# Moving one row tile between two weight halves and reordering norms in a decoder layer

**Profiler page.** One profiled execution on the slowest core, in us unless ns is written; L12 is line 12 of the kernel. 1 busy time (PEld: TensorE's weight loads), 2 busy tenths in 40 slices (PEclk: granted clock), 3 DMA queues, 4 the chain that ended last, 5 costly groups with the idle time before them and its releaser, 6 DMA issues.

```text
span 935.1 us, 15427 instructions; the slowest of 8 cores (928.3 to 935.1 us)
## 1 busy us (share of the span) xinstructions
PE 909.6 (97%) x5187; PEld 465.3 (50%) x5187; DVE 383.5 (41%) x641; ACT 306.8 (33%) x539; POOL 266.6 (29%) x289
## 2 busy tenths in 40 slices
PE   7989999999999999999999999999999999999996
PEld 3556554445555555544455444554445544455442
DVE  3686765233322222249422443224432244322575
ACT  4446766873222222223333001330013300133233
POOL 3143326234433333335333001330013310133112
PEclk9999999999999999999999999999999999999998
DMA  8765369013672221196720404004040050310233
GB/s 171 191 156 187 91 120 180 2 28 64 194 123 46 46 46 15 32 260 123 111 60 1 90 1 79 12 1 91 1 72 19 1 91 1 67 25 1 86 144 154
DMA packets 34778, 74.39 MB, mean 80 GB/s; under 512 B 19966, under 2 KB 20989, under 8 KB 31246
## 3 DMA queue, kind: packets, MB, share of 16 engines
q0 software_dynamic: 7056, 39.85, 23.3%
q1 hardware_dynamic: 27356, 33.27, 11.7%
q10 hardware_dynamic: 290, 0.30, 0.1%
HBM read 94.49 MB, written 10.22 MB: 112 GB/s over the span
## 4 chain that ended last, share of the span: by engine, by line
PE 94%; DVE 2%; ACT 1%; issue 1%; DMA 1%; POOL 0%; POOLq 0%; DVEq 0%; SPq 0%; ACTq 0%
PE bank L352 92%; PE bank L355 1%; DVE X L370 1%; DMA X<-x 1%; ACT L358 1%; ACT X L358 0%; DVE X L367 0%; POOL stats L361 0%; DVE stats L587 0%; DVE hT L370 0%; ACT CC L358 0%; ACT fA L358 0%; DVE X L376 0%; DVE fW L376 0%; DVE X L361 0%
## 5 line engine op out<-in xcount | busy, mean ns | idle before, releaser
L352 PE MATMUL bank<-hT,slot 128*128 128x436 bf16 (+3 forms) x2480 | 469.7, 349 | 1.7 <-ACT X L358 1.1
L352 PEld LDWEIGHTS bank<-hT,slot 128*128 128x128 bf16 x2480 | 239.7, 98 | 215.8 <-issue 7.6
L352 PE MATMUL bank<-slot,CR 128*128 128x512 bf16 (+1 forms) x1384 | 296.3, 377 | 0.0
L358 ACT ACTIVATE fA<-bank 128x436 f32<-128x436 f32 (+2 forms) x215 | 115.5, 544 | 329.0 <-PE bank L352 310.3
L352 PEld LDWEIGHTS bank<-slot,CR 128*128 128x128 bf16 x1384 | 135.4, 98 | 160.0
L370 DVE SCALAR_TENSOR_TENSOR X<-bank,stats,X 128x512 f32<-128x512 f32 (+1 forms) x137 | 102.2, 746 | 117.9 <-PE bank L352 117.9
L358 ACT ACTIVATE fW<-bank 128x436 f32<-128x436 f32 (+2 forms) x103 | 54.8, 534 | 167.0 <-PE bank L352 164.0
L361 POOL TENSOR_TENSOR CR<-fA 128x436 bf16<-128x436 f32 (+1 forms) x69 | 67.5, 980 | 106.6 <-ACT fA L358 102.3
L361 DVE TENSOR_TENSOR CR<-fA 128x436 bf16<-128x436 f32 (+1 forms) x51 | 32.8, 646 | 114.4 <-ACT fA L358 114.4
L361 DVE TENSOR_TENSOR fA<-bank,fA 128x436 f32<-128x436 f32 (+1 forms) x77 | 42.8, 603 | 82.0 <-PE bank L352 81.9
L159 POOL DMA_DIRECT2D slot<-wpk x33 | 18.6, 564 | 176.6 <-PE bank L352 168.4
(11 more groups left out here) (100 smaller groups left out, 473.0 us busy)
## 6 DMA issues: line engine op xcount, KB each, us to landing
slot<-wpk POOLq DMA_DIRECT2D x27, 1024.0 KB, 11.3
X<-x SPq DMA_DIRECT2D x26, 512.0 KB, 10.3
y<-hT SPq DMA_DIRECT2D x16, 512.0 KB, 2.6
X<-x POOLq DMA_DIRECT2D x8, 512.0 KB, 14.3
slot<-wpk POOLq DMA_DIRECT2D x6, 512.0 KB, 14.2
CR<-ck POOLq DMA_DIRECT2D x4, 512.0 KB, 9.1
CR<-cv POOLq DMA_DIRECT2D x4, 512.0 KB, 11.7
CR<-mem SPq DMA_DIRECT2D x2, 512.0 KB, 11.5
```

What stands on the lines that cost most here:

```text
L352: s.op("pe", lambda e: e.matmul(out, lhsT=lhsT, rhs=rhs, start=start, stop=stop), R_, W_)
L358: s.op("act", lambda e: e.activation(out=out, in_=in_, func=func, **kw), R_, W_)
```

**Timings so far.**

| what | before |
|---|---|
| time, median of 3 runs (lowest to highest) | 937.36 us (937.21 to 937.78) |
| the profiled execution's own time | 936.64 us |
| its span, on the slowest core | 935.1 us |
| TensorE matmul (PE) busy | 909.6 us, 97% |
| VectorE (DVE) busy | 383.5 us, 41% |
| ScalarE (ACT) busy | 306.8 us, 33% |
| GpSimd (POOL) busy | 266.6 us, 29% |
| chain that ended last, by engine | PE 94%, DVE 2%, ACT 1%, issue 1%, DMA 1% |

**Task.**

```python
h = rmsnorm(x)
u, v, p, q, gate_logits = split(h @ w_in)       # widths 512, 512, 256, 256, 3*1024
a = gelu(u) * (tril(W_s[g]) @ LN(gelu(v)) + b_s[g])   # per 128-token chunk, 4 groups
b = scale * groupwise_linear(mean_trailing_w(p) - p)  # windows 2, 4, 8, 16
c = cross_attention(q, K, V of rmsnorm(mem))          # 4 heads, 256 memory tokens
merged = sig(g_A)*P_A(a) + sig(g_B)*P_B(b) + sig(g_C)*P_C(c);  x += merged @ w_o
x += relu(rmsnorm(x) @ w_up)**2 @ w_down
y = rmsnorm(x)
```

**Patch.** The first half of each weight load may be followed by another DMA (`mid`), and row tile 4 is issued between the halves of u. The halves of v are issued once tile 0 has landed, not tile 1. The second half of the gain row and four warm-up matmuls are placed after the first `norm_b`. Rows 8 to 11 are issued by SyncE's queue. Squares, inverse roots and scalings of tiles 5 to 11 change places with projections, the outputs of v (`vout`) and `setup_ops`; the keys are computed before the values in `KV`; the pooling windows of block 2 (`WIN(2)`) stand before its `vout`.

```diff
--- before.py
+++ after.py
@@ -409,12 +409,14 @@
             sl = slot_of[nm]
             s.dma("pool", [(slots[sl][:, :], wpk[CH[nm]])], writes=slot_b[sl], owner=slot_b[sl][0], after=after)
 
-        def load_halves(expect, after=()):
+        def load_halves(expect, after=(), mid=None):
             nm = order[ld["n"]]
             assert nm == expect, (nm, expect)
             ld["n"] += 1
             sl = slot_of[nm]
             for a in range(2):
+                if a and mid is not None:
+                    mid()
                 s.dma("pool", [(slots[sl][:, a * 2048:(a + 1) * 2048], wpk[CH[nm]][:, a * 2048:(a + 1) * 2048])],
                       writes=[slot_b[sl][a]], owner=slot_b[sl][a], after=after)
 
@@ -485,10 +487,12 @@
         norm_load(2, xrow(2))
         norm_load(3, xrow(3))
         ACT(tiny[:], onef[0:1, 0:8], AF.Square, [onef_b], [tiny_b])
-        for n in range(2):
+        def gain_row(n):
             bk, bk_b = pb()
             MM(bk[:, :], onef[:], grow[:, n * 512:(n + 1) * 512], True, True, grow_b + [onef_b], [bk_b])
             CP("dve", gb[:, n * 512:(n + 1) * 512], bk[:, :], [bk_b], [gb_b])
+
+        gain_row(0)
 
         def warm(n):
             bk, bk_b = pb()
@@ -853,6 +857,14 @@
 
         def KV():
             w, wb = W("kv", 8)
+            f, f_b = tW()
+            for hp in range(2):
+                bk, bk_b = pb()
+                for k in range(8):
+                    MM(bk[:, 0:256], w[:, k, hp * 128:(hp + 1) * 128], hmT[:, k, :], k == 0, k == 7, hmT_b + [wb], [bk_b])
+                CP("dve", f[:, hp * 256:(hp + 1) * 256], bk[:, 0:256], [bk_b], [f_b])
+            CP("act", kT_p[:].rearrange("p h m -> p (h m)"), f[:], [f_b], [kT_b])
+            s.dma("sp", [(mkT, f[:])], reads=[f_b], owner=f_b)
             for t in range(2):
                 bk, bk_b = pb()
                 for k in range(8):
@@ -861,14 +873,6 @@
                 CP("dve", f[:, 0:256], bk[:, 0:256], [bk_b], [f_b])
                 CP("act", v_p[:, t, :], f[:, 0:256], [f_b], [vp_b])
                 s.dma("sp", [(mv[t * 128:(t + 1) * 128, :], f[:, 0:256])], reads=[f_b], owner=f_b)
-            f, f_b = tW()
-            for hp in range(2):
-                bk, bk_b = pb()
-                for k in range(8):
-                    MM(bk[:, 0:256], w[:, k, hp * 128:(hp + 1) * 128], hmT[:, k, :], k == 0, k == 7, hmT_b + [wb], [bk_b])
-                CP("dve", f[:, hp * 256:(hp + 1) * 256], bk[:, 0:256], [bk_b], [f_b])
-            CP("act", kT_p[:].rearrange("p h m -> p (h m)"), f[:], [f_b], [kT_b])
-            s.dma("sp", [(mkT, f[:])], reads=[f_b], owner=f_b)
 
         def WPO(m):
             wm, wb = slots[slot_of["mrg%d" % m]], slot_b[slot_of["mrg%d" % m]]
@@ -890,10 +894,11 @@
             norm_c(t, gb[:], gb_b)
 
         vmm, vfin, vout, vpart = V(BT[0])
-        warm(4)
-        load_halves("v", after=[xst_b[1]])
+        load_halves("v", after=[xst_b[0]])
         ns = [norm_a([i]) for i in range(4)]
         norm_b(*ns[0])
+        gain_row(1)
+        warm(4)
         norm_b(*ns[1])
         N(0)
         N(1)
@@ -902,7 +907,7 @@
         warm(2)
         norm_b(*ns[2])
         norm_b(*ns[3])
-        load_halves("u")
+        load_halves("u", mid=lambda: load_x(BT[1][0:1], queue="pool"))
         T(1, "act")
         warm(1)
         N(2)
@@ -913,7 +918,7 @@
         T(3)
         vpart(2, 0)
         vpart(3, 0)
-        load_x(BT[1], queue="pool")
+        load_x(BT[1][1:4], queue="pool")
         s.dma("sp", [(bnd[:, B_CUR:B_SC], cb[:, B_CUR:B_SC])], writes=[bnd_b], owner=bnd_b, after=[slot_b[0][0]])
         s.dma("sp", [(cstt[:], cst)], writes=[cst_b], owner=cst_b)
         setup_loads([xst_b[0]])
@@ -936,52 +941,54 @@
         us = [U(0, 0, parts=(1,))]
         N(4)
         us.append(U(0, 1, parts=(1,)))
-        N(5)
         T(4)
         norm_b(*norm_a([6]))
+        N(5)
         us.append(U(0, 2, parts=(1,)))
         us.append(U(0, 3, parts=(1,)))
+        n7 = norm_a([7])
         N(6)
-        T(5, "act")
-        norm_b(*norm_a([7]))
+        norm_b(*n7)
         vmm, vfin, vout, vpart = V(BT[1])
         vmm(0)
+        T(5, "act")
+        P(4)
         N(7)
+        vmm(1)
+        T(6)
+        P(5)
         setup_ops(0)
-        T(6)
-        P(4)
-        vmm(1)
         T(7)
-        load_x(BT[2], queue="pool")
+        load_x(BT[2])
         load_next("kv")
-        P(5)
         setup_mm()
         nx = BT[2]
-        na = norm_new(4)
+        na, nb = norm_new(2), norm_new(2)
         MIX(0, 0, *us[0], tmp=tM)
+        norm_sq(na, 8)
         vmm(2)
         MIX(0, 1, *us[1], tmp=tM)
         P(6)
-        norm_sq(na, 8)
+        norm_sq(na, 9)
+        norm_b(*na)
         MIX(0, 2, *us[2], tmp=tM)
         vmm(3)
-        norm_sq(na, 9)
+        norm_sq(nb, 10)
         MIX(0, 3, *us[3], tmp=tM)
+        N(8)
         P(7)
-        norm_sq(na, 10)
+        norm_sq(nb, 11)
         mem_loads()
         wst_load(1)
         s.dma("sp", [(wpf, wpb)], writes=[wpf_b], owner=wpf_b)
         hst = hist_loads()
-        norm_sq(na, 11)
         vfin()
         Q(1)
+        norm_b(*nb)
+        N(9)
         for i in range(4):
             vout(i)
-        norm_b(*na)
-        N(8)
         WIN(1)
-        N(9)
         us = [U(1, 0)]
         T(8, "act")
         us.append(U(1, 1))
@@ -1028,9 +1035,9 @@
         N(nx[1])
         vfin()
         S(0, 0)
+        WIN(2)
         for i in range(4):
             vout(i)
-        WIN(2)
         S(0, 1)
         us = [U(2, 0, True)]
         AV(0, 0)
```

**Outcome.** New time over old: 0.9944, so faster.

The changed kernel takes 931.91 us (median of 4 runs, 931.53 to 933.56) against 937.53 us, a ratio of 0.9944 with a 95% interval of 0.9926 to 0.9961: faster by 0.6%.

What follows compares the result with a forecast made beforehand. TensorE was taken to bound the kernel, with time won only where it idles or slows: 2.3 + 1.6 - 1 + 2.6 + 1.7 + 1.3 = 8.5 us off, giving 929.0 us, range 925.5 to 933.5.

Steps and rivals of the forecast that it cites:

- the scaling of tile 8: Transpose of tile 8, waiting for a scaling behind four outputs of v: 2.6 us idle and 1.7 us of clock won.
- Tile 4 between the halves of u: Tile 4's rows, loaded before u's second half, land in time: 2.3 us idle plus 1.6 us slower matmuls, less 1 us.
- slower matmuls: Eight matmuls after tile 4's transpose took 3.51 us against 1.89 for the next eight; 1.6 us to be won.
- new short waits: Waits the change might create, place not named; they may take the start's gain of some tenths; not in the sum.
- The order of the third block: A copy queued behind the outputs of v costs 1.3 us; the third block's new order removes it.
- The opening: Start of the kernel: may give some tenths of a us; not in the sum.
- The strongest way to the other side: Late second half of u and tiles 5 to 7 stop TensorE twice, clock falling: 939 us; chance of slower 0.07.

**Why the forecast was right, and which terms were not.**

The main cause of the gain: the scaling of tile 8 no longer waits on VectorE behind four outputs of v, nor its inverse root for the squares of all four tiles of the block. Before, TensorE stood idle for 2.32 to 3.12 us there on every core and five cores then lost clock as well; with this part of the change alone (rows 8 to 11 on SyncE's queue, their norms in pairs, tiles 8 and 9 scaled ahead of the outputs) the kernel took 932.62 us against 936.45, a ratio of 0.9957 where the whole change has 0.9944, and TensorE stood there on no core. The forecast put it at 4.3 us; by that run it is 3.8.

- Tile 4 between the halves of u was to be worth 2.9 us: 2.3 us of idle and 1.6 us of slower matmuls, less 1 us. This step failed. The tile did land 4 us earlier on the slowest core, but its scaling is queued on VectorE behind the inverse root of tile 5, which waits for tile 5's rows, and the change left that order alone: on the slowest core the root of tile 4 was ready at 35.67 us and its scaling started at 38.72. The mean of TensorE's idle time before the transpose of tile 4 over the cores was 1.1 us before and 1.2 us after, and with the tile put back beside the others the time was 930.8 us. The slower matmuls, 1.6 us, were on one core of eight before and on one after. The Trainium skill, page "DVE: scalar operands, raw-bit mode, write accounting and state across instructions", section "5. Flops that outlive an instruction", says that VectorE's queue is one in-order queue; the trace agrees, with the 3.05 us from the ready root to the scaling.
- Placing tile 5's root behind tile 4's scaling removed the idle time before the transpose of tile 4 on all cores; alone it took 929.09 and 930.12 us in two runs, too few to tell a gain from 931.91. On top of the masking put back (next point) it gained nothing (928.66 us against 928.46): tile 5's scaling then waited behind tile 6's root, and TensorE for it, up to 2.39 us. Whether moving all these roots would help, or the rows come too late for it, was not tried.
- The forecast left room for "new short waits", but did not see the one that the diff writes down: the masking of the position weights (`setup_ops(0)`), moved behind P of tile 5, starts on VectorE after the last transpose before the matmuls that need it. It cost 1.87 us on every core and a fall of the clock on six; with it alone put back, the kernel took 928.46 us, ratio 0.9919.
- The order of the third block, its pooling windows ahead of its outputs of v, was forecast at 1.3 us. The idle time of 1.34 us in the first attention is gone on every core. With both moves above made and this order alone undone, 1.44 us came back and the mean span over the cores rose by 1.6 us; the time rose by only 0.35 us.
- The opening was left as "some tenths". The first transpose starts, on the mean of the cores, at 12.1 and 12.5 us in the two profiles with the old opening (the kernel before, and tile 8's part alone) and at 11.1 to 11.5 us in the six with the new one: about a microsecond earlier. Which of the opening's edits gives it, and how much of it reaches the time, was not tried.
- The strongest way to the other side, TensorE stopping at 37 us for the second half of u, did not come: those matmuls ran through in 5.34 us, as before.

The forecast of 929.0 us had the direction right and was 2.9 us low. One of its terms, 2.9 us, was worth nothing, and a loss of 2.3 us or more was not in it, so that it came this near is in part luck: the earlier opening was not in the sum either. On the mean span over cores and runs, an estimate from these runs comes close to the whole: 4.0 us for tile 8's part, 1.6 for the windows and some 0.9 for the opening, less 2.8 for the masking, make 3.7, where the mean span fell from 931.5 to 927.8 us. The time fell by more, 5.6 us, and not all of that is accounted for: the slowest core's span lay 3.3 us above the mean before and 2.3 after, and the kernel before itself took between 936.45 and 937.53 us (medians) when measured again. The forecast also read the stands from one core: core 6's 2.32 us before tile 4 was the second longest of eight, between 0 and 2.55.

**What to carry to other kernels.**

An earlier load helps only up to the next operation that stands in between on an in-order engine: follow the tile through each engine's queue, and ask what each operation ahead of it waits for. When a diff moves small set-up work later, find its first user and count what still lies between on that engine. On several cores, read a stand on all of them before pricing it, since the time is that of the core that loses most.

**What the runs showed of the hardware.**

Stands of TensorE, its idle times before an operation, of one length had two prices. After the stand of 1.87 us before the matmuls with the masked weights the granted clock of 50 to 55 us was 0.66 to 0.70 on five cores, on core 3 it was 0.91 and then 0.75, and on cores 0 and 5 it stayed at 1.00. From the matmuls with the masked weights to the transpose of tile 10 it took 19.17 us on core 0 (49.75 to 68.92) and 20.86 us on core 3 (53.28 to 74.14): the fall costs 1.7 us on these two. Before the change the same was seen after tile 8: from its transpose to the last of the block, 9.36 us on core 0 (66.79 to 76.15), whose clock fell, and 7.76 us on core 1 (63.45 to 71.21), whose clock did not, with stands of 2.34 us on both. In the fallen stretches matmuls of 512 columns run at the lower level, 1.2 GHz: eight in 3.47 us, against 1.89. The Trainium skill, page "TensorE: Matmul & The Clock Gate", section "Wait — 56ns, not 53.3ns?", gives 426.7 ns from start to start at the lower level and 215.7 ns at 2.4 GHz; the trace's eighths, 434 and 236 ns with the last one's tail in them, lie near, and the sixteen matmuls by which a row of 24 (5.34 us) exceeds one of 8 (1.89 us) come to 215.6 ns each.
